# A chunked recurrence: the state advanced by one operation, and spare identity products before four steps of the join

## The chip, the cores and the metric

The kernel runs on one core of a Trainium2 chip. The metric is the device time of one execution in microseconds (us), the lower the better. The whole program is one launch; it is float32 throughout.

## The reference, cut to what matters

The program is two model blocks in a row. The change touches one stage of the second, a recurrence over 512 latent and 256 context tokens with 16 heads of width 64, run forwards and backwards. In chunks of 64 tokens, with S the state of a head (64x64), it comes to this (notation, not code of the reference):

```
per chunk:  u  = inv * (G v) + (inv * K) S        # inv: inverse of a unit triangular 64x64 matrix
            y  = R S + rb_v v + rb_u u
            S' = diag(decay) (S + T^T v + B^T u)
keys:       kk / |kk| per head          output:  (y - mean) / std per head, then gain, bias, gate
```

The inverse of each chunk's triangular matrix comes from 32x32 blocks: two diagonal blocks are inverted element by element, and joined by products of small blocks.

## The kernel before, in words

The 16 heads are worked in 8 pairs, two heads side by side in 128 columns. Each pair has 12 scan steps (768 tokens in chunks of 64); direction z=0 walks forwards and z=1 backwards in the same step. Every engine runs its own instruction list in the order in which the code is written; nothing is reordered by a planner. `plan_recurrence` only gives each product its PSUM bank, and from that come the waits: `open_(key)` makes TensorE wait until whoever last used those banks has freed them, `taken(key)` until the consumer has copied the result, `close` tells the consumer.

Beside scan step i of pair p, `beside(p, i)` issues the preparation of pair n = p + 1 and the first loads and sums of pair m = p + 2. The order on TensorE for one pair is:

- steps 0 to 3: side transposes R, K, B of pair n, the remaining joins of pair p, and at steps 2 and 3 the small blocks of pair n (`blocks_of`, L3574);
- after step 3 VectorE masks the blocks and transposes them (L2798), and GpSimd inverts the diagonal blocks element by element (`invert_blocks`, L1450 and L1451, 60 operations in a chain); meanwhile TensorE does steps 4 to 10;
- at step 10 TensorE turns the finished output of pair p - 1 (`read_out`, L3707), which GpSimd writes (L1496 to L1498) after it has inverted the blocks of pair n;
- at step 11 and behind it comes the join chain of group 0 of pair n: `join` (L3587), copied by ScalarE (L1895); `inverse` (L3598), copied (L1904, L1905); `turned_keys` (L3609), copied (L1911); then `scan_u` of step 0 of pair n (L3662).

A scan step is: `scan_u` on TensorE (L3662, L3665), two copies of u by ScalarE (L1932), the four state products with T and v and the four with B and u (L3692), and on VectorE an addition to the old state (L2830) and a multiplication by the decay (L2833), which `scan_u` of the next step waits for. The squares for the norms are 12 small ScalarE operations for the keys and 8 for the output (L1860).

Of the kernel before, what the change touches and what calls it, by code (L numbers as in the profile page):

```python
# [22 lines left out]
P = 128  # L23
# [8 lines left out]
W = 512  # L32
# [58 lines left out]
def constants():  # L91
# [49 lines left out]
    c["rw_own"] = np.stack([f % CH // SUB == 0, f % CH // SUB == 1, f // CH == 0, f // CH == 1, np.full(P, GN_EPS)], 1)  # L141
# [288 lines left out]
def plan_recurrence(plan, norm):  # L430
# [97 lines left out]
    for p in range(-1, RW_PAIRS):  # L528
        for i in range(RW_STEPS):
            if p >= 0:  # L530
                plan.add("act", "rw_u", p, i, width=2, bank=0)
                scan_states(p, i)
            beside(p, i)
# [92 lines left out]
def build(nc, a, out, debug=None):  # L626
# [255 lines left out]
    c_strict, c_incl, c_tri, c_own = n.take(2, RW_TILES, CH), n.take(2, CH), n.take(2, SUB), n.take(5)  # L882
# [19 lines left out]
    state = n.take(2, 2, 2, CH)  # L902
# [8 lines left out]
    ends, w_end = n.take(2, RW_STEPS, 2, 2), n.take(2, 2, RW_STEPS)  # L911
# [140 lines left out]

    def state_of(p, i):

        return RW_STEPS * p + i + 1
# [478 lines left out]
    def _(act):  # L1534
# [321 lines left out]
        def sums_of_squares(to, x, kept, n):  # L1856

            for i in range(n):
                t, h = divmod(i, 2)
                ins = A(kept[:, t, h * HD:(h + 1) * HD], x[:, t, h * HD:(h + 1) * HD], ACT.Square, accum_out=to[:, i:i + 1])  # L1860
            link(ins)

        def key_norms(p):
            act.wait_ge(sem("rw_keys_weighed"), p + 1)
            if p >= 1:
                act.wait_ge(sem("rw_scaled"), rw_scaled(p - 1, "T", 0))
            sums_of_squares(rw_s[:, 0:12], kk, e_pos[0], 12)
            A(rw_s[:, 12:24], rw_s[:, 0:12], ACT.Sqrt).then_inc(sem("rw_kk_norm"), 1)

        def read_out_norms(p):  # L1870
            act.wait_ge(sem("rw_y_centred"), p + 1)
            sums_of_squares(rw_s[:, 40:48], yd[1], yd[0], 8)
            A(rw_s[:, 32:40], rw_s[:, 40:48], ACT.Sqrt, scale=1.0 / HD, bias=c_own[:, 4:5]).then_inc(sem("rw_y_std"), 1)

        def side(p, kind, z):
# [8 lines left out]
            elif kind == "sum_ex":  # L1884
                A(flat(kh[p % 2][z]), ps[:, 0:TOK], ACT.Exp, scale=-1.0)
                ins = A(w_end[:, p % 2, z, :], ps[:, TOK:TOK + RW_STEPS], ACT.Exp, scale=-1.0)
# [59 lines left out]
        def beside(p, i):  # L1946
# [29 lines left out]
            elif i == 4:  # L1976
                if p >= 0:
                    turned_keys(p, 2)
                if goes_on:
                    side(n, "T", 0)  # L1980
                    side(n, "T", 1)
            elif i == 6:
                if goes_on:
                    group_values(n, 0)
                if p >= 1:
                    read_out_norms(p - 1)
                if follows:
                    key_norms(n + 1)
# [24 lines left out]
        key_norms(0)  # L2013
# [14 lines left out]
        read_out_norms(RW_PAIRS - 1)  # L2028
# [5 lines left out]
    def _(dve):  # L2034
# [709 lines left out]

        def key_scales(p):

            dve.wait_ge(sem("rw_kk_norm"), p + 1)
# [21 lines left out]

        def mask_ends(p, z):  # L2770

            taken(dve, "rw_side", p, "sum_ex", z)
            own = c_own[:, 2:4].unsqueeze(1).to_broadcast([P, RW_STEPS, 2])
            V.tensor_tensor(ends[:, p % 2, :, z, :], w_end[:, p % 2, z, :].unsqueeze(2).to_broadcast([P, RW_STEPS, 2]), own, ALU.mult)
# [50 lines left out]
        def scan_state(p, i):  # L2825
            if i + 1 == RW_STEPS:
                return
            old, new = (state[:, b % 2] for b in (i, i + 1))
            ps = two_banks(full(dve, "rw_state", p, i), CH).unsqueeze(2).to_broadcast([P, 2, 2, CH])
            ins = V.tensor_tensor(new, ps, old, ALU.add)  # L2830
            free(ins, "rw_state", p, i)
# [29 lines left out]
        def beside(p, i):  # L2861
# [34 lines left out]
            elif i == 11:  # L2896
                if goes_on:
                    zero_state(n)
# [975 lines left out]
```

## Time and profile before

| | |
|---|---|
| time before, median of 3 runs | 4438.79 us (4434.44 to 4445.06) |
| the profiled execution's own time | 4436.67 us |
| its span in the trace | 4435.4 us |
| the recurrence's eight pairs | about 3168 to 3845 us of the span |

The trace times every instruction. A float32 product of the code is two matrix instructions in the trace, each with its weight load, so 16 products of a join show as 32 records, and a transpose by the identity is one. PEclk is the clock granted to TensorE as a share of 2.4 GHz; 0.5 is 1.2 GHz, and a figure between is the mean of a stretch that had both.

### The profile page before, as it was taken

The page shows a single profiled execution, that of the slowest core. Times are in us where ns is not written, and L with a number is a line of the kernel's source. Part 1 is how long each engine was busy: PE and PEld are TensorE (multiplying, and loading weights), DVE is VectorE, ACT ScalarE, POOL GpSimd, SP SyncE. Part 2 cuts the span into 40 slices and gives each one's busy share as a digit, 9 for nine tenths or more (in the row PEclk, how much of TensorE's full clock was granted, in tenths as well). Part 3 has the DMA queues.
Part 4 walks back from the last instruction along what each step waited for, and adds up shares of the span by engine and source line. Part 5 has one row for each costly group of instructions (what it writes and reads, how often), then busy time and mean ns, then how long its engine had stood idle before and what let it go on. Part 6 is the DMA issues. An engine that isn't in the chain of part 4 may idle for free.

```text
span 4435.4 us, 75903 instructions
## 1 busy us (share of the span) xinstructions
PE 3960.7 (89%) x32251; PEld 2491.0 (56%) x32251; DVE 1445.5 (33%) x2712; ACT 1093.9 (25%) x2628; POOL 1319.2 (30%) x1294
## 2 busy tenths in 40 slices
PE   8999999998999899998899998997577676869999
PEld 7977887877888444663233333443455555433443
DVE  4333332233144221553111114214455555242223
ACT  2032111002201321551222222004244444231111
POOL 4334323333354102110011010114788768110000
PEclk9999999999999999998899999998677767889999
DMA  4254211222222212552799997225101110259999
GB/s 163 78 174 146 81 63 67 86 87 84 95 78 96 69 38 73 150 170 105 269 345 351 348 351 296 95 85 172 46 28 38 53 32 9 101 214 409 407 406 365
DMA packets 277199, 701.23 MB, mean 158 GB/s; under 512 B 27489, under 2 KB 78081, under 8 KB 276609
## 3 DMA queue, kind: packets, MB, share of 16 engines
q1 hardware_dynamic: 250608, 637.58, 38.9%
q0 software_dynamic: 26256, 58.79, 4.9%
q8 instruction: 260, 4.26, 0.4%
q14 instruction: 75, 0.61, 0.0%
HBM read 654.61 MB, written 38.93 MB: 156 GB/s over the span
## 4 chain that ended last, share of the span: by engine, by line
PE 35%; POOL 7%; DMA 5%; ACT 4%; DVE 3%; issue 3%; SPq 0%; POOLq 0%; DVEq 0%; ACTq 0%
PE banks L3397 10%; PE banks L2964 6%; PE banks L3423 4%; DMA ring<-in_moe_w 3%; PE banks L3407 3%; POOL arena L1451 3%; POOL arena L1450 2%; PE banks L3370 2%; PE banks L3431 1%; PE banks L3553 1%; ACT arena L1795 1%; PE banks L3718 1%; PE banks L3506 1%; PE banks L3574 1%; PE banks L3692 1%
## 5 line engine op out<-in xcount | busy, mean ns | idle before, releaser
L2964 PE MATMUL banks<-ring,arena 128*128 128x512 f32 x1248 | 541.8, 594 | 0.4 <-DVE arena L2510 0.4
L3005 PE MATMUL banks<-arena 128*128 128x256 f32 x2256 | 506.0, 380 | 3.6 <-DVE arena L2065 3.6
L3397 PE MATMUL banks<-ring,arena 128*64 128x512 f32 x2048 | 471.4, 600 | 13.3 <-DMA ring<-in_moe_w 8.0
L3005 PEld LDWEIGHTS banks<-arena 128*128 128x128 f32 x2256 | 435.0, 199 | 58.8 <-issue 3.1
L2964 PEld LDWEIGHTS banks<-ring,arena 128*128 128x128 f32 x1248 | 235.8, 191 | 288.8 <-issue 286.2
L3005 PE MATMUL banks<-ring,arena 128*128 128x256 f32 x1584 | 356.4, 383 | 2.2 <-DVE arena L2374 1.6
L3005 PEld LDWEIGHTS banks<-ring,arena 128*128 128x128 f32 x1584 | 314.6, 216 | 36.7 <-DVE arena L2374 2.4
L3397 PEld LDWEIGHTS banks<-ring,arena 128*64 128x64 f32 x2048 | 140.2, 137 | 326.4 <-issue 320.3
L1260 POOL TENSOR_TENSOR arena<-ring 128x1024 f32<-128x1024 f32 x47 | 117.1, 2492 | 637.3 <-PE banks L3005 621.2
L3005 PE MATMUL banks<-arena,ring 128*128 128x256 f32 x1280 | 283.0, 379 | 1.2 <-ACT arena L1647 0.7
L3423 PE MATMUL banks<-ring,arena 128*64 128x512 f32 x1024 | 259.3, 657 | 8.1 <-ACT arena L1816 7.1
L3005 PEld LDWEIGHTS banks<-arena,ring 128*128 128x128 f32 x1280 | 243.0, 190 | 35.8 <-issue 1.4
L2664 DVE TENSOR_TENSOR arena<-banks,arena 64x512 f32<-64x512 f32 x64 | 44.5, 695 | 564.9 <-ACT arena L1809 564.9
L1809 ACT ACTIVATE arena<-banks 64x512 f32<-64x512 f32 x64 | 37.7, 590 | 592.0 <-PE banks L3397 592.0
L3423 PEld LDWEIGHTS banks<-ring,arena 128*64 128x64 f32 x1024 | 81.2, 151 | 152.0 <-issue 139.3
L2637 DVE TENSOR_TENSOR arena<-arena,banks 128x512 f32<-128x512 f32 x112 | 70.7, 683 | 259.0 <-PE banks L3370 259.0
L1269 POOL TENSOR_TENSOR arena<-ring,arena 128x1024 f32<-128x1024 f32 x47 | 119.9, 2551 | 98.1 <-PE banks L3005 96.2
L2065 DVE TENSOR_TENSOR arena<-arena 128x1024 f32<-128x1024 f32 x55 | 116.3, 2114 | 87.2 <-PE banks L3005 80.7
L1582 ACT ACTIVATE arena<-banks 128x512 f32<-128x512 f32 x30 | 17.9, 597 | 488.4 <-PE banks L3005 488.4
L1795 ACT ACTIVATE arena<-banks,mod,mod_a 128x64 f32<-128x64 f32 (+1 forms) x384 | 118.0, 425 | 64.0 <-PE banks L3324 33.7
L1451 POOL TENSOR_TENSOR arena<-arena 128x30 f32<-128x30 f32 (+14 forms) x240 | 126.2, 526 | 18.8
L1450 POOL TENSOR_TENSOR arena<-arena 128x30 f32<-128x30 f32 (+14 forms) x240 | 121.0, 504 | 26.6 <-DVE arena L2798 8.5
(459 smaller groups left out, 5937.4 us busy)
## 6 DMA issues: line engine op xcount, KB each, us to landing
ring<-in_moe_w SPq DMA_DIRECT2D x768, 512.0 KB, 8.4
ring<-in_w_in SPq DMA_DIRECT2D x21, 2048.0 KB, 7.7
ring<-in_ada_w SPq DMA_DIRECT2D x12, 2048.0 KB, 8.2
ring<-in_ada_w SPq DMA_DIRECT2D x24, 1024.0 KB, 5.4
ring<-in_w_up SPq DMA_DIRECT2D x8, 2048.0 KB, 8.4
ring<-in_w_down SPq DMA_DIRECT2D x8, 2048.0 KB, 7.9
ring<-in_na_w_qkv SPq DMA_DIRECT2D x6, 2048.0 KB, 7.9
ring<-in_w_in SPq DMA_DIRECT2D x8, 1024.0 KB, 6.4
```

The lines of the kernel that those rows point to most:

```text
L1260: nc.gpsimd.tensor_tensor(s1, a21, a22, ALU.add).then_inc(sem("weights_added"), 1)
L1269: nc.gpsimd.tensor_tensor(s4, a12, s2, ALU.subtract).then_inc(sem("weights_added"), 1)
L1450: link(G.tensor_tensor(kept, Y[:, j:j + 1, j + 1:SUB].to_broadcast(shape), Y[:, 0:j, j:j + 1].to_broadcast(shape), ALU.mult))
L1451: ins = G.tensor_tensor(rest, rest, kept, ALU.subtract)
L1795: ins = A(x_chosen[:, b, 4 * half + k, lo:hi], ps[:, k, lo:hi], ACT.Identity, bias=shift, scale=scale)
L2065: V.tensor_tensor(to, x, y, ALU.subtract).then_inc(sem("tokens_added"), 1)
L2964: ins = mm(ps[:, 0:ncol], lhs(k), rhs(k), start=(k == 0 and first), stop=(k == nk - 1))
L3005: ins = mm(ps[:, HW * j:HW * (j + 1)], lhs[:, k, j, :] if len(lhs.shape) == 4 else lhs[:, k, P * j:P * (j + 1)], rhs[:, k, :], start=(star ...
L3370: ins = mm(open_("moe_add", l, e, kind, t, n), selT[rows, b, t * P:(t + 1) * P], y_l[rows, b, :], start=True, stop=True)
L3397: ins = mm(ps, x_chosen[:, b, k, 0:CAP_L], w[x][:, n * W:(n + 1) * W], start=(k == 0), stop=(k == KD - 1))
L3407: ins = mm(ps[r:r + CAP_C, :], x_chosen[:, b, k, CAP_L:SLOTS], w[:, n * W:(n + 1) * W], start=(k == 0), stop=(k == KD - 1))
L3423: ins = mm(ps, hidT[:, k, 0:CAP_L], w[:, n * W:(n + 1) * W], start=(k == 0), stop=(k == KD - 1))
```

## The change

Four things change in the recurrence, and nothing elsewhere. First, the state: TensorE adds the old state into PSUM with an identity product per direction (`keep_state`), so VectorE does one multiplication of PSUM by the decay. The state of step 0 is a broadcast zero. The half for z=1 is issued ahead of the wait for u. Second, u of both directions lies in one bank and is copied by one operation. Third, the squares are one operation for the keys and one for the output, their sums are VectorE reductions, and the roots of both are taken together. Fourth, `keep_busy` issues three products of the identity with a broadcast column, 512 wide, which nobody reads, ahead of `join`, `inverse`, `turned_keys` of group 0 and of `scan_u` of step 0.

```
+        def keep_busy(ps, n):
+            for _ in range(n):
+                mm(ps[:, 0:W], ident[:, :], c_sum[:, :, :].rearrange("p z s -> p (z s)")[:, 0:1].to_broadcast([P, W]), start=True, stop=True)
+
         def join(p, g):
-            ps = four_banks(open_("rw_x", p, g), SUB)
+            ps = open_("rw_x", p, g)
+            if g == 0:
+                keep_busy(ps, 3)
+            ps = four_banks(ps, SUB)
             pe.wait_ge(sem("rw_blocks_back"), p + 1)
...
         def inverse(p, g):
-            ps = four_banks(open_("rw_inv", p, g), CH)
+            ps = open_("rw_inv", p, g)
+            if g == 0:
+                keep_busy(ps, 3)
+            ps = four_banks(ps, CH)
             taken(pe, "rw_x", p, g)
...
         def turned_keys(p, g):
+            ps = open_("rw_tk", p, g)
+            if g == 0:
+                keep_busy(ps, 3)
             taken(pe, "rw_inv", p, g)
...
         def scan_u(p, i):
+            ps = open_("rw_u", p, i)
+            if i == 0:
+                keep_busy(ps, 3)
             taken(pe, "rw_gv", p, g)
             taken(pe, "rw_tk", p, g)
-            ps = two_banks(open_("rw_u", p, i), P)
...
-            pe.wait_ge(sem("rw_state_ready"), state_of(p, i))
-            for z, t, c, rows in scan_rows(i):
-                ins = mm(ps[rows, z, :], tkT[:, c, k, z, :], state_at(i, z), start=False, stop=True)
+            if i:
+                taken(pe, "rw_state", p, i - 1)
+                for z, t, c, rows in scan_rows(i):
+                    ins = mm(ps[rows, 0:P], tkT[:, c, k, z, :], state_at(i, z), start=False, stop=True)
...
+        def keep_state(p, i, z):
+            ps = two_banks(bank(plan["rw_state", p, i]), P)
+            mm(ps[:, z], ident[:, :], state_at(i, z), start=True, stop=False)
+            _, t, c, rows = scan_rows(i)[z]
+            for hd in range(2):
+                d = slice(hd * CH, (hd + 1) * CH)
+                mm(ps[d, z, d], th[p % 2][z][rows, t, d], RW_V[p % 2][rows, t, d], start=False, stop=False)
+
         def scan_states(p, i):
+            if goes_on:
+                keep_state(p, i, 1)
             taken(pe, "rw_u", p, i)
-                ps = two_banks(open_("rw_state", p, i), CH)
-                for x, values, first in ((th, RW_V[p % 2], True), (bh, u, False)):
+                ps = two_banks(open_("rw_state", p, i), P)
+                keep_state(p, i, 0)
...
         def scan(p, i):
-            ps = two_banks(full(act, "rw_u", p, i), P)
-            for z in range(2):
-                _, c = rw_chunk(i, z)
-                rows = slice(c * CH, (c + 1) * CH)
-                ins = A(u[rows], ps[rows, z], ACT.Copy)
-            free(ins, "rw_u", p, i)
+            free(A(u, full(act, "rw_u", p, i)[:, 0:P], ACT.Copy), "rw_u", p, i)
...
         def scan_state(p, i):
-            ins = V.tensor_tensor(new, ps, old, ALU.add)
-            V.tensor_tensor(new, new, ends[:, p % 2, i].unsqueeze(3).to_broadcast([P, 2, 2, CH]), ALU.mult).then_inc(sem("rw_state_ready"), 1)
+            ps = two_banks(full(dve, "rw_state", p, i), P)
+            ends = w_end[:, p % 3, :, i].unsqueeze(2).to_broadcast([P, 2, P])
+            free(V.tensor_tensor(state[:, (i + 1) % 2], ps, ends, ALU.mult), "rw_state", p, i)
```

The next two pieces are TensorE's list of the join chain of one pair, from the end of step 11 to `scan_u` of step 0. Here a row counts products of the code, and `psum_freed_act` is the wait that `open_` and `taken` turn into when ScalarE is the one waited for. Before, with L3587 the join, L3553 the K transposes, L3598 the inverse, L3609 the turned keys and L3662 `scan_u`:

```order
L3587 MATMUL banks<-arena 32x32 [waits psum_freed_act,rw_blocks_back]
L3587 MATMUL banks<-arena 32x32 x15
L3553 MATMUL banks<-ident,arena 128x128 [waits rw_scaled,psum_freed_act]
L3553 MATMUL banks<-ident,arena 128x128 x5
L3598 MATMUL banks<-arena,ring 64x32 [waits psum_freed_act]
L3598 MATMUL banks<-arena,ring 64x32 x15
L3609 MATMUL banks<-ring,arena 64x64 [waits psum_freed_act]
L3609 MATMUL banks<-ring,arena 64x64 x15
L3662 MATMUL banks<-arena,ring 64x64 [waits psum_freed_act]
L3662 MATMUL banks<-arena,ring 64x64 x3
```

The changed kernel's list of the same place on TensorE, in which L3568 is the spare product, L3583 the join, L3541 the transposes, L3597 the inverse, L3611 the turned keys and L3666 `scan_u`:

```order
L3568 MATMUL banks<-arena,ident 128x512 [waits psum_freed_act]
L3568 MATMUL banks<-arena,ident 128x512 x2
L3583 MATMUL banks<-arena 32x32 [waits psum_freed_act,rw_blocks_back]
L3583 MATMUL banks<-arena 32x32 x15
L3541 MATMUL banks<-ident,arena 128x128 [waits rw_scaled,psum_freed_act]
L3541 MATMUL banks<-ident,arena 128x128 x5
L3568 MATMUL banks<-arena,ident 128x512 [waits psum_freed_act]
L3568 MATMUL banks<-arena,ident 128x512 x2
L3597 MATMUL banks<-arena,ring 64x32 [waits psum_freed_act]
L3597 MATMUL banks<-arena,ring 64x32 x15
L3568 MATMUL banks<-arena,ident 128x512 [waits psum_freed_act]
L3568 MATMUL banks<-arena,ident 128x512 x2
```

Three spare products now stand ahead of each of the join, the inverse, the turned keys (and, below the piece, `scan_u`), and each three stand behind a wait of their own for the banks that they write.

The last piece is one scan step on TensorE in the changed kernel, a step below 4 with no read-out products. Before, this place held the four L3692 products with T and the four with B behind the wait for u.

```order
L3670 MATMUL banks<-arena,ring 64x128 [waits psum_freed_dve]
L3670 MATMUL banks<-arena,ring 64x128
L3690 MATMUL banks<-arena,ident 128x128
L3694 MATMUL banks<-ring,arena 64x64 x2
L3690 MATMUL banks<-arena,ident 128x128 [waits psum_freed_dve,psum_freed_act]
L3694 MATMUL banks<-ring,arena 64x64 x2
L3708 MATMUL banks<-arena 64x64 x4
```

One identity product (L3690) and two products with T moved ahead of the wait for u; a second identity product, two with T and the four with B are behind it.

## Rows read from the trace of the kernel before

**Rows 1.** The first line of the page.
```profile
span 4435.4 us, 75903 instructions
```

**Rows 2.** Busy time by stretch; PEclk is the granted clock.
```profile
core 0: us, PE busy (x) PEld busy (x) DVE busy (x) ACT busy (x) POOL busy (x), PEclk, DMA share, GB/s
...
3168.00:3845.00 677.00, 491.26 (x11059) 383.04 (x11060) 340.42 (x411) 283.61 (x901) 473.90 (x566) 0.73 0.12 37
...
3882.00:4435.00 553.00, 500.35 (x3821) 213.09 (x3821) 160.65 (x318) 108.10 (x236) 14.00 (x14) 0.96 0.91 361
```

**Rows 3.** Timeline around 3507 us: start, duration, engine, line.
```profile
3504.01 0.26 POOL L1451 TENSOR_TENSOR arena<-arena 128x30 f32<-128x30 f32 x1
...
3506.57 2.03 DVE L2807 STREAM_TRANSPOSE arena<-arena 128x1024 f32<-128x1024 f32 x1
...
3508.49 2.06 POOL L1498 TENSOR_TENSOR ring<-ring 128x512 f32<-128x512 f32 x1
...
3510.69 1.09 PE L3707 MATMUL banks<-ident,ring 128*128 128x128 f32 x4 [5.67 <-POOL ring L1498]
```

**Rows 4.** Timeline of pair 4 from its join product on.
```profile
3514.41 0.37 PE L3587 MATMUL banks<-arena 32*32 32x32 f32 x32
...
3515.40 0.85 PE L3553 MATMUL banks<-ident,arena 128*128 128x128 f32 x6 [0.62 <-ACT ring L1895]
...
3516.29 0.81 ACT L1889 ACTIVATE arena<-banks 128x768 f32<-128x768 f32 x1 [0.98 <-PE banks L3553]
...
3517.35 0.49 PE L3598 MATMUL banks<-arena,ring 32*64 32x32 f32 x32 [1.10 <-ACT arena L1889]
...
3519.08 1.14 PE L3609 MATMUL banks<-ring,arena 64*64 64x64 f32 x32 [1.23 <-ACT ring L1905]
...
3520.97 0.69 PE L3662 MATMUL banks<-arena,ring 64*64 64x64 f32 x8 [0.75 <-ACT ring L1911]
```

**Rows 5.** Weight loads of back-to-back 128x512 products, full clock.
```profile
3816.35 0.19 PEld L3718 LDWEIGHTS banks<-ring,h 128*128 128x128 f32 x1 [0.24 <-issue]
3816.78 0.19 PEld L3718 LDWEIGHTS banks<-ring,h 128*128 128x128 f32 x1 [0.24 <-issue]
```

**Rows 6.** Windows from join product to next transpose, pairs 1, 2, 4, 5, 6.
```profile
3254.90:3292.20 37.30, 24.34 (x726) 19.93 (x726) 27.57 (x25) 13.09 (x31) 27.17 (x15) 0.64 0.25 78
3340.00:3377.80 37.80, 27.25 (x734) 21.74 (x732) 26.35 (x26) 13.54 (x34) 27.75 (x15) 0.55 0.27 83
3514.40:3555.40 41.00, 26.31 (x734) 21.10 (x732) 19.87 (x21) 13.52 (x33) 25.73 (x15) 0.62 0.23 71
3604.40:3646.50 42.10, 28.91 (x734) 22.82 (x732) 21.59 (x24) 13.53 (x34) 26.11 (x15) 0.50 0.22 69
3695.30:3729.40 34.10, 23.62 (x725) 19.15 (x723) 23.88 (x24) 13.52 (x33) 26.59 (x15) 0.70 0.05 14
```

**Rows 7.** Windows of the first part of the stretches of pairs 5 and 6.
```profile
3604.40:3614.80 10.40, 6.01 (x142) 4.78 (x141) 6.24 (x6) 3.62 (x10) 9.93 (x7) 0.50 0.14 39
3695.30:3704.80 9.50, 5.04 (x140) 4.00 (x139) 6.39 (x6) 3.62 (x10) 9.11 (x6) 0.68 0.14 42
```

**Rows 8.** One line each: duration ns min/median/max, first and last start.
```profile
L1932 ACT ACTIVATE arena<-banks x192: 259/272/274, 3178.3 to 3838.1; 64x128 f32<-64x128 f32 x192
...
L2830 DVE TENSOR_TENSOR arena<-banks,arena x88: 423/425/426, 3179.7 to 3833.2; 128x256 f32<-128x256 f32 x88
...
L2833 DVE TENSOR_TENSOR arena<-arena x88: 424/522/1812, 3180.2 to 3833.7; 128x256 f32<-128x256 f32 x88
...
L1860 ACT ACTIVATE arena<-arena x96: 238/240/257, 3083.6 to 3665.2; 128x64 f32<-128x64 f32 x96
```

**Rows 9.** Two neighbouring GpSimd operations of the solve, and VectorE's.
```profile
3497.91 0.52 POOL L1451 TENSOR_TENSOR arena<-arena 128x168 f32<-128x168 f32 x1
...
3498.49 0.42 DVE L2833 TENSOR_TENSOR arena<-arena 128x256 f32<-128x256 f32 x1
...
3498.51 0.75 POOL L1450 TENSOR_TENSOR arena<-arena 128x150 f32<-128x150 f32 x1
```

More of the change, by code:

```diff
@@ L530, in plan_recurrence @@
             if p >= 0:
-                plan.add("act", "rw_u", p, i, width=2, bank=0)
+                plan.add("act", "rw_u", p, i, bank=0)
                 scan_states(p, i)
@@ L901, in build @@
     n.take(256)
-    state = n.take(2, 2, 2, CH)
+    state, no_state = n.take(2, 2, P), n.take(1).to_broadcast([P, P])
     kk_at = n.at
@@ L910, in build @@
     u = n.take(P)
-    ends, w_end = n.take(2, RW_STEPS, 2, 2), n.take(2, 2, RW_STEPS)
+    w_end = n.take(3, 2, RW_STEPS)
     bonus, products_kept, vb = n.take(2, 8), n.take(LT, P), n.take(LT, P)
@@ L1854, in flat, with squares, roots @@
             return x.rearrange("p a b -> p (a b)")
[L1856 to L1864, printed above, removed]
-            if p >= 1:
[L1866 to L1873, printed above, removed]
+        def squares(p):
+            if p + 2 < RW_PAIRS:
+                act.wait_ge(sem("rw_keys_weighed"), p + 3)
+                if p >= 0:
+                    full(act, "rw_tk", p, RW_GROUPS - 1)
+                ins = A(kh[p % 2][1], kk, ACT.Square)
+            if p >= 1:
+                act.wait_ge(sem("rw_y_centred"), p)
+                ins = A(yd[0], yd[1], ACT.Square)
+            ins.then_inc(sem("rw_squared"), 1)
+        def roots(p):
+            act.wait_ge(sem("rw_squares_summed"), p + 3)
+            if p + 2 < RW_PAIRS:
+                ins = A(rw_s[:, 12:24], rw_s[:, 0:12], ACT.Sqrt)
+            if p >= 1:
+                ins = A(rw_s[:, 32:40], rw_s[:, 40:48], ACT.Sqrt, scale=1.0 / HD, bias=c_own[:, 2:3])
+            ins.then_inc(sem("rw_roots"), 1)
         def side(p, kind, z):
@@ L1981, in beside @@
                     side(n, "T", 1)
+            elif i == 5:
+                if p >= 1 or follows:
+                    squares(p)
             elif i == 6:
@@ L2012, in _ @@
                 A(xt[:, c, half * SUB:(half + 1) * SUB], c_tri[:, 1, :], ACT.Copy)
-        key_norms(0)
+        squares(-2)
+        roots(-2)
         side(0, "sum", 0)
@@ L2027, in _ @@
         turn_out(RW_PAIRS - 2)
-        read_out_norms(RW_PAIRS - 1)
+        squares(RW_PAIRS)
+        roots(RW_PAIRS)
         turn_out(RW_PAIRS - 1)
@@ L2768, in _ @@
         scaled = [0]
[L2770 to L2774, printed above, removed]
         def sum_bonus(p):
@@ L2876, in beside @@
                 sum_bonus(n)
-            elif i == 5 and goes_on:
-                mask_g(n, 0)
+            elif i == 5:
+                if goes_on:
+                    mask_g(n, 0)
+                if p >= 1 or follows:
+                    sum_squares(p)
             elif i == 6 and goes_on:
@@ L2910, in _ @@
                 scale(0, kind, z)
-        for z in range(2):
-            mask_ends(0, z)
         for p in range(-1, RW_PAIRS):
@@ L2918, in _ @@
         centre(RW_PAIRS - 1)
+        sum_squares(RW_PAIRS)
         normalise(RW_PAIRS - 1)
@@ L3649, in state_at @@
         def state_at(i, z):
-            return state[:, i % 2, z].rearrange("p h d -> p (h d)")
+            return state[:, i % 2, z] if i else no_state
         def scan_u(p, i):
```

56 lines of the change are left out of this document (25 added, 31 removed).

## The prediction

> **What bounds the kernel now.** The page gives the span [rows 1]. The busy time by stretch comes next [rows 2]: in the 677 us of the recurrence's eight pairs TensorE is busy for 491 us at a mean granted clock of 0.73, with the DMA engines at 12%, so this stretch is neither full of matrix work nor waiting for memory. It is a cycle of waits. Behind it, the experts are loaded at a DMA share of 0.91 [rows 2]; their loads start when the recurrence has ended, so what the recurrence gains or loses arrives at the end one for one.
>
> The timeline shows the cycle. GpSimd ends its chain of small operations at 3504.27, VectorE has the blocks turned back at 3508.60, and GpSimd writes the output of an earlier pair until 3510.55; TensorE waits for that last write for 5.67 us and then turns it [rows 3]. From there TensorE leads. It passes step 11, the join chain of the next pair and steps 0 to 3, which end in the blocks that VectorE turns at 3555.4 (the end of the window of pair 4 [rows 6]). Then GpSimd takes over again, and TensorE's steps 4 to 10 run in its shadow. So of TensorE's work only the part from the turn to the blocks is on the path, some 38 to 45 us per pair. This part runs slowly: its granted clock was 0.50 to 0.70, mean 0.60 [rows 6], because TensorE had been idle before it.
>
> **The spare products.** Back-to-back 128x512 records start 0.43 us apart at full clock [rows 5]. A float32 product is two records, so one spare product takes 0.86 us, three take 2.58 us, and the four groups of a pair take 10.3 us. For eight pairs that is 83 us. What hides of it is read group by group from the order and from the join chain [rows 4].
>
> Join: its own wait is for the blocks, back at 3508.60, and TensorE comes to it at 3514.41 without any idle time [rows 3, 4]. The three products ahead of it are paid in full: 2.58 us. Only pairs 0 and 1, with no earlier output to turn, wait there for the blocks and hide them.
>
> Inverse: `open_` for its four banks waits for the last holder of each. Two of them were last held by the K transposes, whose copy is the ScalarE row that ends at 3517.10. The 1.10 us that TensorE idled before L3598 is that same wait [rows 4]. The spares stand behind `open_`, so they start when the wait is over, not in it. Paid in full: 2.58 us.
>
> Turned keys: their banks were those of the inverse, so `open_` is the wait of 1.23 us for the copy of the inverse [rows 4], and the spares again stand behind it: 2.58 us.
>
> Step 0: its bank is free long before, so here the spares do run inside the wait of 0.75 us [rows 4], and 1.83 us is left.
>
> The sum is 9.57 us per pair, 76.6 us for eight, less 5.2 us for the two joins that hide: 71.4 us at full clock. Where the clock is still at 1.2 GHz, a group takes up to 5.2 us. Pair 5 enters the chain at 0.50, pair 6 mostly at full clock [rows 7]; I take half of the pairs to pay 2 us more in their first group, 8 us in all. Bounds are 0 and 21 (all eight pairs in full).
>
> **What the clock gives back.** The same first part of the chain took 10.40 us at a clock of 0.50 and 9.50 us at 0.68 [rows 7], which is 5.0 us per unit of clock. From the mean of about 0.59 to full clock that is 2.05 us a pair, 16 us for eight. The rest of the stretch is steps 0 to 3. Whole stretches took 42.1 us at 0.50, 41.0 at 0.62, 37.8 at 0.55 and 34.1 at 0.70 [rows 6]: slopes between 9 us per unit (first to second) and 40 (first to last). They scatter because stretches also differ in stalls, and the shortest one had a DMA share of 0.05 against 0.22. I take 14 us per unit, nearer to the lower end, since it has to be shared with those, and a clock higher by 0.15 on average: the spares are some 10 us past by then, but the identity products of the state keep TensorE fuller. That is 2.1 us for seven pairs, 15 us. Together the clock gives back 31 us. Bounds: nothing, and 98 us (40 per unit, from 0.60 to 0.95, seven pairs).
>
> A rule speaks for more. The Trainium skill, TensorE: Matmul & The Clock Gate, section "What's actually happening", says that the throttled state is the default and that activity releases it; taken alone it would have the whole chain at 2.4 GHz. The rows show both levels inside this chain and no spare product yet, and they agree that idling precedes the low level. That rule's case is the first rival below.
>
> **The scan step.** One copy of u replaces two of 0.27 us [rows 8], so u comes 0.28 us earlier. Behind the wait, a second identity product of two 128-column records takes its place: six such records took 0.85 us [rows 4], so two add 0.2 to 0.3 us, while four short records moved ahead of the wait. I take zero for the 40 steps on the path (steps 11 and 0 to 3 of eight pairs). Bounds are a gain of 11 us (40 times 0.28) and a loss of 8 (40 times 0.2, at the lower clock). VectorE's second operation, 0.52 us at the median in 88 steps [rows 8], is worth nothing on TensorE's path, because the products of `beside` stand between two steps and cover it; without that cover it would be 0.5 us a step.
>
> It has an indirect worth. This operation reads two SBUF operands and its duration runs up to 1.81 us, where the addition from PSUM always takes 0.42 [rows 8]. When it meets GpSimd's chain, the GpSimd operation beside it is lengthened: 0.75 us where its larger neighbour took 0.52 [rows 9]. That is 0.23 us for five such steps of a pair and seven pairs, 8 us off a chain that is on the path. Bounds 0 and 12.
>
> **The squares.** Twenty operations of 0.24 us [rows 8] shrink to two, at steps 5 and 6, in the shadow of GpSimd's chain: worth nothing, except ahead of the first pair, 1 us. The two added reductions lie in the same shadow; if their cover were gone, they would cost some 2 us a pair.
>
> **Sum.** 71.4 + 8 - 16 - 15 + 0 - 8 - 1 = +39.4 us on the profiled execution's 4436.7 us, thus 4476.1. That execution was 2.1 us below the median of the runs shown, so I forecast 4478 us against the median. A measurement of this kernel can tell about 0.2%, 9 us, from no change.
>
> **Rivals.**
>
> *The clock pays for the spares (faster).* At 40 us per unit and 0.95 in the whole stretch, 98 us come back in seven pairs against 79 paid; with the 9 us of the other terms the sum is -28, 4411 us. For it: the shortest stretch had the highest clock. Against it: pairs 1 and 2 differ by 0.09 in clock and by 0.5 us in length [rows 6]. It decides from the point where a stretch, spares included, is shorter than now, that is, where steps 0 to 3 give back more than 7 us a pair. Chance 0.13.
>
> *It cancels.* About twice the give-back that I took, within 0.2%: chance 0.08.
>
> *The spares hide in the waits after all.* If those of 1.10 and 1.23 us covered them too, 2.3 us less is paid per pair, 19 us: 4459 us. Against it stands the order of `open_`. Chance 0.12.
>
> *The spares don't raise the clock.* They multiply by a broadcast column, and no row of this trace has such a product. Then nothing comes back and more of them run at 1.2 GHz: +70 to +140 us, 4509 to 4579. Chance 0.07.
>
> My forecast holds the remaining 0.60. Slower by over 0.2%: 0.60 + 0.12 + 0.07 = 0.79; same 0.08; faster 0.13. The range leaves out the first rival and the last: 4437 to 4512 us, which holds the case that cancels and the bounds of the first-group and scan terms on either side. The forecast's own range is 4455 to 4500.
>
> **What the profile after should show.** Spare records 0.43 us apart, 24 x 8 = 192 in all, and most at full clock; the idle time before inverse and turned keys still there, ahead of the spares and not ahead of the products; from the read-out turn to L3666 about 7 us more than now; a clock near 1.0 from the join chain on and about 0.75 later; GpSimd's chain 1 us shorter; TensorE still early at step 10. I am wrong if the spares start before ScalarE's copies end, if the stretch of steps 0 to 3 shortens by 7 us or more, or if steps 4 to 10 come out of GpSimd's shadow.

## The result and the profile after

| | before | changed |
|---|---|---|
| median us | 4438.59 (4434.44 to 4445.06, 4 runs) | 4474.7 (4463.11 to 4480.06, 4 runs) |
| profiled execution, span | 4436.67, 4435.4 | 4463.11, 4461.8 |
| first GpSimd key weighing to last output product | 800.1 | 837.7 |

The change makes the kernel slower: the ratio is 1.0076, 95% interval 1.0063 to 1.0089. The forecast was 4478 us.

The profiled execution of the changed kernel is its fastest, 11 us below the median, and its unchanged code ahead of the recurrence took 10.4 us less than in the trace before (3071.4 us against 3081.8). So the two traces are compared inside the recurrence, on the third row of the table: +37.6 us.

Windows of the changed kernel, columns as in [rows 2]:

```profile
3150.00:3872.00 722.00, 617.13 (x11558) 441.01 (x11558) 245.41 (x311) 229.15 (x543) 450.75 (x568) 0.88 0.11 35
...
3909.00:4461.00 552.00, 500.94 (x3822) 213.02 (x3821) 160.87 (x318) 107.93 (x236) 13.99 (x14) 0.96 0.91 361
```

TensorE is busier in the recurrence (85% where it was 73%) and its clock is higher (0.88 for 0.73), yet the stretch is longer. The experts' part takes 552 us as before, so the loss arrives at the end one for one.

The join chain of pair 4, timeline of the changed kernel (L3568 spare products, L3583 join, L3541 transposes, L3597 inverse, L3611 turned keys, L3666 `scan_u`). It answers to [rows 4]:

```profile
3517.89 2.85 PE L3568 MATMUL banks<-arena,ident 128*128 128x512 f32 x6
...
3520.67 0.34 PE L3583 MATMUL banks<-arena 32*32 32x32 f32 x32
...
3522.46 0.81 ACT L1885 ACTIVATE arena<-banks 128x768 f32<-128x768 f32 x1 [0.98 <-PE banks L3541]
...
3523.53 2.82 PE L3568 MATMUL banks<-arena,ident 128*128 128x512 f32 x6 [1.10 <-ACT arena L1885]
...
3526.28 0.49 PE L3597 MATMUL banks<-arena,ring 32*64 32x32 f32 x32
...
3528.02 2.82 PE L3568 MATMUL banks<-arena,ident 128*128 128x512 f32 x6 [1.25 <-ACT ring L1901]
...
3530.78 0.69 PE L3611 MATMUL banks<-ring,arena 64*64 64x64 f32 x32
```

The two waits are still there, 1.10 and 1.25 us long. They now stand ahead of the spares, and the spares follow when the wait is over. All records of the line together say the same:

```profile
L3568 PE MATMUL banks<-arena,ident x192: 592/592/1220, 3130.9 to 3804.0; 128*128 128x512 f32 x192
...
  ACT ring L1901: 20.7, 16
  ACT arena L1885: 17.1, 14
```

The last two rows are idle time that ends in a spare product (us, times). Each wait stands in them twice, once for the weight load and once for the product; the products' own share is 10.0 us in 8 waits and 7.7 us in 7. At the inverse's own line no wait for a copy is left.

The clock. Windows of the changed kernel from the join to the blocks' transpose, pairs 1 to 4 and 6, as in [rows 6]:

```profile
3243.40:3283.40 40.00, 31.92 (x763) 21.98 (x762) 17.82 (x19) 12.15 (x28) 24.78 (x15) 0.91 0.23 73
3335.20:3373.60 38.40, 31.45 (x760) 21.69 (x760) 9.62 (x15) 11.87 (x27) 20.10 (x12) 0.92 0.24 76
3424.70:3470.10 45.40, 37.23 (x763) 25.85 (x762) 9.03 (x15) 11.92 (x27) 20.56 (x13) 0.77 0.21 64
3520.70:3566.00 45.30, 37.52 (x763) 25.98 (x762) 9.42 (x15) 11.92 (x27) 20.97 (x13) 0.77 0.22 65
...
3707.40:3744.40 37.00, 29.38 (x756) 20.11 (x756) 9.31 (x14) 11.87 (x27) 20.93 (x13) 1.00 0.04 13
```

Over seven pairs the mean clock is 0.87 (before 0.60) and the mean length 41.7 us (before 38.9). The clock does come, but it doesn't stay. Here is pair 3's stretch in two parts, and the eight us ahead of the fall:

```profile
3424.70:3446.00 21.30, 16.96 (x245) 10.09 (x244) 3.06 (x3) 6.56 (x14) 20.44 (x13) 1.00 0.25 76
3446.00:3470.10 24.10, 20.27 (x522) 15.76 (x518) 5.97 (x12) 5.36 (x13) 0.12 (x1) 0.57 0.17 53
...
3438.20:3446.20 8.00, 6.58 (x126) 5.29 (x126) 3.06 (x3) 3.92 (x8) 7.68 (x5) 1.00 0.49 153
```

The chain with the spares runs at the upper level, 2.4 GHz. Eight us behind the last spare product, in step 1, the level falls to 1.2 GHz, and steps 2 and 3 run slowly. Over those eight us TensorE was 82% busy with small products and transposes, with one idle time of 1.42 us. Pairs 4 and 7 fell back seven to eight us behind their last spare product too. The stretches of pairs 3 and 4 took 45 us, those of pairs 1, 2, 5 and 6 took 37 to 40.

A scan step of the last pair, where eight output products fill every wait. Timeline of the changed kernel (L1924 copies u, L3690 adds the old state, L3694 is a product with T, L3734 an output product):

```profile
3850.98 0.28 ACT L1924 ACTIVATE arena<-banks 128x128 f32<-128x128 f32 x1 [3.76 <-PE banks L3670]
...
3851.46 0.49 PE L3690 MATMUL banks<-arena,ident 128*128 128x128 f32 x2
...
3851.88 0.33 PE L3694 MATMUL banks<-ring,arena 64*64 64x64 f32 x4
...
3852.14 0.49 PE L3690 MATMUL banks<-arena,ident 128*128 128x128 f32 x2
...
3852.56 0.27 PE L3694 MATMUL banks<-ring,arena 64*64 64x64 f32 x2
...
3853.17 3.70 PE L3734 MATMUL banks<-ring,h 128*128 128x512 f32 x8
...
3856.80 0.45 PE L3666 MATMUL banks<-arena,ring 64*64 64x64 f32 x8
...
3857.66 0.28 ACT L1924 ACTIVATE arena<-banks 128x128 f32<-128x128 f32 x1 [3.76 <-PE banks L3670]
```

The same step before the change:

```profile
3820.31 0.56 ACT L1932 ACTIVATE arena<-banks 64x128 f32<-64x128 f32 x2 [3.76 <-PE banks L3665]
...
3821.64 3.70 PE L3718 MATMUL banks<-ring,h 128*128 128x512 f32 x8
...
3825.27 0.45 PE L3662 MATMUL banks<-arena,ring 64*64 64x64 f32 x8
...
3826.13 0.56 ACT L1932 ACTIVATE arena<-banks 64x128 f32<-64x128 f32 x2 [3.81 <-PE banks L3665]
```

One step to the next takes 6.68 us where it took 5.82. The two identity products are 0.84 of it: from each pair of records to the next small product it is 0.42 us. (The wait of 0.15 us for u is gone, and the products with T, now in two parts, take about as much more.) The two records account for 0.21 of the 0.42 (a quarter of the 0.43 us of 512 columns [rows 5], twice). The other 0.2 is paid at the change of the tile's size, half of it between the first and the second record and half behind the last. Every group of long products pays it: eight records take 8 x 0.43 = 3.44 us, and the next product starts 3.63 us after their start, both before (3821.64 to 3825.27) and after. It was there to be read.

Steps 0 to 3, the ones on the path in the other pairs, are another case. Here is step 1 of pair 1 in each trace, at full clock. Before:

```profile
3271.03 0.45 PE L3662 MATMUL banks<-arena,ring 64*64 64x64 f32 x8
...
3272.60 0.34 PE L3692 MATMUL banks<-ring,arena 64*64 64x64 f32 x8 [0.75 <-ACT arena L1932]
...
3272.99 0.49 PE L3598 MATMUL banks<-arena,ring 32*64 32x32 f32 x32
```

After:

```profile
3263.56 0.45 PE L3666 MATMUL banks<-arena,ring 64*64 64x64 f32 x8
...
3265.79 0.49 PE L3597 MATMUL banks<-arena,ring 32*64 32x32 f32 x32
```

Before, TensorE waited 0.75 us for u in each of these steps; the identity product that stands ahead of the wait now fills it. From `scan_u` to the next group's product it is 2.23 us for 1.96, so such a step costs 0.27 us more. In the last pair the products that read the state (L3676 and L3680 before) had filled all but 0.15 us of that wait, and there both identity products are paid. At 1.2 GHz the price is higher in steps 0 to 3 too: the same distance in step 2 of pair 4 was 2.52 us before and is 3.40 us now, 0.87 us more, as the wait for u stayed at 0.74 us while the products took twice their time.

GpSimd's chain and VectorE's one remaining operation per step (L2827), to set beside [rows 9]:

```profile
3502.81 0.54 POOL L1447 TENSOR_TENSOR arena<-arena 128x168 f32<-128x168 f32 x1
...
3503.43 0.47 POOL L1446 TENSOR_TENSOR arena<-arena 128x150 f32<-128x150 f32 x1
...
3503.88 0.42 DVE L2827 TENSOR_TENSOR arena<-banks,arena 128x256 f32<-128x256 f32 x1 [5.50 <-PE banks L3708]
3503.98 0.48 POOL L1447 TENSOR_TENSOR arena<-arena 128x150 f32<-128x150 f32 x1
```

The 128x150 operation takes 0.47 us where it took 0.75, and the one that runs beside VectorE takes 0.48, so nothing lengthens it any more.

Where the 37.6 us come from, from the same stretches in both traces (each figure rounded by itself):

| part | measured | predicted |
|---|---|---|
| read-out turn to join, six pairs (3.5 to 7.1 us each) | +21.5 | +23.5 (six groups, and 8 for slow first groups) |
| join to blocks' transpose, pairs 0 to 6 (38.85 to 41.67) | +19.7 | +19.9 (2.8 a pair) |
| last pair, join to last output product (107.3 to 116.3) | +9.0 | about +5 |
| blocks' transpose to end of GpSimd's chain, pairs 1 to 7 (0.86 less in 1 to 6, 0.3 in 7) | -5.5 | -8 |
| first key weighing to the first pair's blocks' transpose (36.5 to 32.8) | -3.7 | -1 |
| all else | -3.6 | |

### The profile page after: what moved, and what is told of

It is laid out like the page before. It is cut to its first block, busy times and chain, and to the rows that moved or that the text cites. A ratio compares the mean times of both kernels' runs of the same rounds, so it can differ in the third digit from the quotient of the medians.

```text
span 4461.8 us, 76256 instructions
## 1 busy us (share of the span) xinstructions
PE 4082.4 (91%) x32763; PEld 2547.6 (57%) x32763; DVE 1350.3 (30%) x2617; ACT 1036.4 (23%) x2228; POOL 1290.1 (29%) x1294
## 4 chain that ended last, share of the span: by engine, by line
PE 35%; POOL 7%; DMA 6%; DVE 3%; ACT 3%; issue 2%; SPq 0%; POOLq 0%; DVEq 0%; ACTq 0%
PE banks L3385 10%; PE banks L2952 6%; DMA ring<-in_moe_w 5%; PE banks L3411 3%; POOL arena L1447 3%; POOL arena L1446 3%; PE banks L3395 3%; PE banks L3568 2%; PE banks L3358 2%; PE banks L3419 1%; PE banks L3734 1%; PE banks L3690 1%; ACT arena L1791 1%; PE banks L3494 1%; PE banks L3541 1%
## 5 line engine op out<-in xcount | busy, mean ns | idle before, releaser
L2658 DVE TENSOR_TENSOR arena<-banks,arena 64x512 f32<-64x512 f32 x64 | 44.5, 695 | 561.1 <-ACT arena L1805 561.1
L2827 DVE TENSOR_TENSOR arena<-banks,arena 128x256 f32<-128x256 f32 x88 | 37.4, 425 | 410.0 <-PE banks L3708 410.0
L1447 POOL TENSOR_TENSOR arena<-arena 128x30 f32<-128x30 f32 (+14 forms) x240 | 125.7, 524 | 18.8
```

What stands on the lines that cost most here:

```text
L1447: ins = G.tensor_tensor(rest, rest, kept, ALU.subtract)
```

## The experiments

Each gives its median over five rounds and the ratio to the kernel before on the same chip, with its 95% interval; 0.1% is 4.4 us. "Stalls" is the idle time in front of the records of the small blocks (L3562 after, L3574 before) that no releaser explains. "Over all lines" is the same sum for every line of TensorE in the recurrence: 30.7 us before, 22.5 in the changed kernel.

The first theory: the four groups cost what they take, because they stand behind the waits; the rivals are that the clock pays for them, and that the loss comes from the state step. Four kernels test this.

**e1, no spares.** The changed kernel with

```
-                keep_busy(ps, 3)
+                keep_busy(ps, 0)        # at all four places
```

> The changed kernel without its 96 spare products, all else as it is. Theory (the spares are paid in full behind their waits, the clock gives back a third of it): the terms left are the shorter GpSimd chain (-8 us), the squares (-1) and some clock from the identity products of the state (-8), so about 4421 us, between 4410 and 4435, faster than before by 0.4%. Rival (the clock pays for the spares, and the rise of 36 us comes from the identity products or the new waits): 4475 us or more. In the trace, the theory wants the idle time before inverse and turned keys as before, and a shorter distance from the read-out turn to step 0 by at least 7 us against the changed kernel.

Measured: 4434.51 us, 0.9993 (0.9981 to 1.0005). The spares thus cost 0.83% here, 37 us. That is less than expected, since the kernel without them is no faster than before. Its clock in the stretches from join to blocks' transpose is 0.69, and they last 39.9 us. One thing in its trace was in no theory, here against the kernel before (who waited, for what: us, times, longest). Before:

```profile
PE banks L3574 <- issue: 21.9, 12, 5.1
```

Without spares:

```profile
PE banks L3562 <- issue: 38.8, 15, 6.4
```

TensorE stands still for 39 us inside the small blocks, 17 us more (over all lines 40.2, 9.5 more). One of the longest of these stalls in the timeline:

```profile
3449.27 0.80 SPq L1083 DMA_DIRECT2D ring<-spill_a  x2
3455.34 0.54 PE L3562 MATMUL banks<-arena 64*32 64x32 f32 x21 [6.35 <-issue]
```

and in windows of that place:

```profile
3448.80:3455.30 6.50, 0.19 (x23) 0.10 (x10) 0.91 (x2) 0.00 (x0) 0.00 (x0) 0.63 0.59 181
3455.30:3462.00 6.70, 6.66 (x183) 5.30 (x184) 0.42 (x1) 1.73 (x5) 0.00 (x0) 0.50 0.02 6
```

But for 0.91 us of VectorE at its start no engine does anything. The loads move 181 GB/s, and when they have ended, TensorE goes on, at half clock.

The trace also shows what comes just before such a stall ends. The loading of the instruction lists is a DMA queue of its own in it, with packets of 16 KB. In the window 3448.90 to 3455.40 that queue has

```profile
q8 instruction: 1, 0.02, 0.9%
```

and this one packet lands at 3453.82; TensorE goes on 1.52 us later. In the fourteen traces there are 189 stops of over 1 us without a releaser in the recurrence (3090 to 3870 us). 179 of them (95%) end 1.1 to 1.6 us behind the landing of a packet of this queue; of moments picked at random 7% do. So in these stalls TensorE waits for its own instructions. Why a packet comes late is not shown: loads ran in many of the stalls, but in one of 2.18 us in this trace (from 3712.12) no transfer but such a packet did.

**e2, only the spares.** The kernel before, with `keep_busy(ps, 3)` at the same four places.

> The kernel before with the 96 spare products at the same four places, and nothing else of the change. Theory: +79 us for the spares, -16 in the join chain and some -8 behind it from the clock, thus about 4493 us (4480 to 4505), slower than the changed kernel, since the other parts are worth 17 us there. Rival (the clock pays for the spares): 4440 us or less. Rival (they bring no clock at all): 4510 us or more, with a granted clock in the stretches from join to blocks no higher than the 0.50 to 0.70 of before.

Measured: 4508.57 us, 1.0146 (1.0132 to 1.0161). The clock in the stretches rose from 0.60 to 0.80, so the spares do raise it by themselves, and their cost is far above what it gives back. The stalls are 44.5 us for 21.9 (over all lines 50.2 for 30.7), and this difference is more than the 16 us of the miss.

**e3, spares in the waits.** Inverse and turned keys write their spares to the bank of step 0, which is free, ahead of their own `open_`:

```
         def inverse(p, g):
+            if g == 0:
+                keep_busy(open_("rw_u", p, 0), 3)
             ps = open_("rw_inv", p, g)
-            if g == 0:
-                keep_busy(ps, 3)
```

> The changed kernel with the three spare products of the inverse and of the turned keys moved ahead of the wait for their banks, by writing them into the bank of step 0, which is free; so they run while ScalarE copies. Theory: of 2.8 us each, 1.10 and 1.23 us are hidden, 2.3 us a pair, 19 us in all: 4456 us (4450 to 4462). Rival (the place does not matter, as the wait is hidden by something else or the clock falls when the work is earlier): no change from 4475 us.

Measured: 4458.95 us, 1.0041 (1.0028 to 1.0053), 0.35% or 15.5 us less than the changed kernel. The stalls are alike (17.4 and 16.4), so the place alone is worth that. Timeline of e3, pair 4:

```profile
3518.56 0.34 PE L3583 MATMUL banks<-arena 32*32 32x32 f32 x32
...
3520.15 2.75 PE L3568 MATMUL banks<-arena,ident 128*128 128x512 f32 x6
3520.35 0.81 ACT L1885 ACTIVATE arena<-banks 128x768 f32<-128x768 f32 x1 [0.98 <-PE banks L3541]
...
3522.83 0.49 PE L3597 MATMUL banks<-arena,ring 32*64 32x32 f32 x32
...
3526.03 0.69 PE L3611 MATMUL banks<-ring,arena 64*64 64x64 f32 x32
```

The spares now start with the copy that they wait beside, and join to turned keys takes 7.5 us instead of 10.1. But a group of 2.7 us is longer than the wait: the copy ends at 3521.16 and the inverse starts at 3522.83.

**e4, one in each wait.** As e3 with one spare product instead of three at inverse, turned keys and step 0, and none at the join.

> The changed kernel with one spare product instead of three, ahead of the waits for the banks of inverse and turned keys and at step 0, and none ahead of the join. One product is 0.86 us and some 0.2 us of drain, so it fits in waits of 1.10 and 1.23 us and sticks out by 0.3 us at step 0. Theory: cost 8 x 0.3 = 2 us at full clock, up to 8 us more where the clock is low, against some clock gained; about 4417 us, within 8 us of the kernel without spares. Rival (spares are worth their time when they hide): at least 15 us below the kernel without spares.

Measured: 4421.2 us, 0.9953 (0.994 to 0.9966): faster than both kernels, and by 0.40%, 18 us, faster than no spares at all. Timeline of e4, pair 4:

```profile
3508.65 1.02 PE L3568 MATMUL banks<-arena,ident 128*128 128x512 f32 x2
3509.91 0.50 PE L3597 MATMUL banks<-arena,ring 32*64 32x32 f32 x32 [0.24 <-ACT arena L1885]
3510.34 1.13 PE L3568 MATMUL banks<-arena,ident 128*128 128x512 f32 x2
3511.65 0.69 PE L3611 MATMUL banks<-ring,arena 64*64 64x64 f32 x32 [0.18 <-ACT ring L1901]
```

A rest of each wait is left (0.24 and 0.18 us of 1.10 and 1.23), so these spares delay nothing there, and the clock in the stretches rises from 0.69 to 0.78. Over all lines the stalls are 38.9 us for 40.2.

The next three split the other edits, in which e1 had missed.

**e5, the state alone.** The kernel before with the new state and u copied whole, the old squares, no spares.

> The kernel before with the new state and the single copy of u alone: no spare products, and the squares as before. Theory (squares lie in GpSimd's shadow and are worth 1 us; the identity products of the state cost TensorE 0.87 us in a step that it fills, 6.68 against 5.82 us in the last pair, and give some clock elsewhere): within 4 us of the changed kernel without spares, that is, about 0.999 of before. Rival (the squares are what that kernel gained, the state loses): 1.002 of before or more.

Measured: 4441.77 us, 1.0007 (0.9994 to 1.0019). No gain; stalls of 39.0 us. The clock in the stretches is 0.75 where it was 0.60, so the identity products raise it too.

**e6, all but the state.** The kernel before with the squares in one piece and u copied whole:

```
-            ps = two_banks(full(act, "rw_u", p, i), P)
-            for z in range(2):
...
-                ins = A(u[rows], ps[rows, z], ACT.Copy)
+            free(A(u, full(act, "rw_u", p, i)[:, 0:P], ACT.Copy), "rw_u", p, i)
```

> The kernel before with the squares in one piece and u copied whole from one bank, with the state as before (eight products, two VectorE operations) and no spares. Theory: u comes 0.28 us earlier in 40 steps that lead, at most 11 us, less where TensorE still had products to issue; 1 us for the squares: 0.9975 to 0.999 of before, 4 to 11 us faster; the last pair's steps keep 5.82 us, GpSimd's chain keeps its 39.5 us. Rival (one copy of 128 partitions only takes away what was hidden): 1.000 of before.

Measured: 4431.56 us, 0.9978 (0.9969 to 0.9987), a small gain. Its last pair takes 104.6 us (e1: 112.8), which is where the identity products are paid. But GpSimd's chain takes 39.4 us a pair (e1: 38.9) and the clock stays at 0.62 (e1: 0.69).

**e7, e6 with one spare product in each wait**, as in e4.

> As the run with the old state, plus one spare product in each of the three waits (inverse, turned keys, step 0). Theory: the gain of the hidden spares is the clock, some 10 us as with the new state, and the old state saves 0.87 us in each filled step of the last pair (6 us) but gives back 0.7 us of GpSimd's chain a pair (5 us) and has less matrix work to hold the clock: about 0.995 of before, within 6 us of the new state with one spare in each wait. Rival (the identity products are what holds the clock, and spares without them give it only for a moment): 0.998 of before or more.

Measured: 4430.59 us, 0.9968 (0.9955 to 0.9981). With the old state the small spares are worth 0.1%, inside the intervals, though the stalls rose beside them (over all lines from 39.4 to 49.1 us); with the new state (e1 to e4) they were worth 0.4%.

The last five ask whether the stalls depend on where an instruction stands in the list. They add 128 instructions that cost nothing, in pair 0's join, where TensorE waits for GpSimd's chain (23.7 us before):

```
         def join(p, g):
...
+            if p == 0 and g == 0:
+                for _ in range(32):
+                    mm(ps[:, 0:32], ident[:, :], ident[:, 0:32], start=True, stop=True)
```

**e8, e1 with these.**

> The changed kernel without spares, plus 32 tiny products (64 records, 128 instructions) in the long wait ahead of the first pair's join. They cost nothing there; they only move everything behind them in TensorE's instruction list by 128 instructions. Theory (the stalls of 2 to 10 us a stretch inside the small blocks, in which TensorE waits for nothing that the trace shows, are its instructions coming late, so they depend on where in the list and in the transfers they fall): stalls in the blocks sum to something else than the 40 us of that kernel, by 10 us or more, and the time moves by about as much. Rival (the stalls belong to the work there): 40 us again within 5, and the same time within 4 us.

Measured: 4418.85 us, 0.9955 (0.9942 to 0.9969), 0.38% less than e1. Stalls:

```profile
PE banks L3562 <- issue: 18.5, 9, 4.1
...
PE banks L3598 <- issue: 10.5, 4, 4.0
```

The second row is the inverse, which had none in e1. So the stalls have for the most part moved to other lines: over all lines they are 34 us for 40.2, a difference of 6 us where the time differs by 17.

**e9, the changed kernel with these.**

> The changed kernel as it is, with 128 hidden instructions (32 tiny products) ahead of the first pair's join. Its stalls in the blocks are 18 us in eight stretches, near the 21 us that the kernel without spares has when shifted. Theory: it holds no more than 0 to 30 us of such stalls whatever the shift, so the time is 1.0076 of before within 0.003. Rival (its rise over before is itself an accident of position): 1.003 or less.

Measured: 4481.65 us, 1.0086 (1.0068 to 1.0103). No gain; its stalls had been low and stayed so (16.4 before, 15.9 us now). Over all lines they are 25.7 us for 22.5. Between e8 and e9 the spares cost 1.31%, 58 us, though e9 has some 8 us less of stalls over all lines.

**e10, e4 with these.**

> One spare product in each of three waits and the new state, shifted by the same 128 hidden instructions. Unshifted it had 36 us of stalls in the blocks and 0.9953 of before. Theory: the shift takes the stalls to about 20 us as it did for the kernel without spares, thus 0.992, some 4405 us, the fastest so far. Rival (the shift helps only the list in which it was tried): 0.995 or more, with stalls of 36 us or more.

Measured: 4421.73 us, 0.9961 (0.9948 to 0.9974): as e4, though the stalls fell from 33.0 to 25.8 us (over all lines from 38.9 to 36.0). Against e8 it is 0.06% slower, inside the intervals: beside the shifted kernel without spares, one spare product in each wait gains nothing.

**e11, e7 with these.**

> Old state, u whole, squares in one piece, one spare in each of three waits, shifted by 128 hidden instructions. Unshifted 0.9968 with 36 us of stalls. Theory: 10 to 15 us fewer stalls, 0.994. Rival: no change or a rise, with the stalls at 36 us or more.

Measured: 4423.77 us, 0.9957 (0.9942 to 0.9973). The stalls rose, from 31.8 to 44.2 us (over all lines from 49.1 to 52.3), and the time didn't follow.

**e12, the kernel before with these.**

> The kernel before, shifted by 128 hidden instructions, nothing else. It has 25 us of stalls in the blocks. Theory: they change by up to 10 us either way and the time with them, 0.998 to 1.003 of before. This run tells how much of any comparison here is position. Rival: the same within 2 us in both.

Measured: 4439.21 us, 0.9996 (0.9985 to 1.0006); stalls of 25.2 us for 21.9, and over all lines 30.6 for 30.7. The gain of e8 is thus not one that any kernel has from these instructions.

So the stalls in the blocks differ between 16 and 45 us from kernel to kernel, over all lines between 22 and 52. Instructions that cost nothing move them from line to line and change their whole sum by 6 us at most. In e1 they explain a part of the miss (9.5 us more of them than before); e8 comes out where e1 was expected with 6 us less of them, and what gave the other 11 us stays open. The stretches' mean clock is 0.74 there for 0.69, and a stall is idle time that the level can fall in, as it did in the window above. What the end of a stall follows is shown, a packet of the instruction queue; what makes that packet late is not, as no run here removed the loads.

Four kernels lie within each other's intervals at the fast end, between 0.9953 and 0.9961: e4, e8, e10 and e11. Which of them is best is open. All beat both kernels of the study.

## Why the prediction was right, and where its terms were not

**The spares stand behind the waits: right.** The order of `open_` decided it, and e3 shows it by the reverse: moved ahead of `open_`, the same spares cost 15.5 us less (the rival of hidden spares had 19 us for this difference).

**Their price: slightly too small.** A group takes 2.78 us, not 2.58, for the 0.2 us at the change of the tile's size. For the 30 groups that are paid that is 6 us. The first groups began in part at 1.2 GHz, as predicted, and took 2.78 to 4.19 us: 4.5 us more in pairs 1 to 7 than at full clock, where the prediction had 8. (Its working read the 0.68 of pair 6 as mostly full clock; 0.68 is the upper level for about a third of the time.) From the read-out turn to step 0 the distance grew by 10.2 us in the mean of pairs 2 to 7, where the prediction had announced about 7.

**What the clock gives back: somewhat too small.** The prediction took 4.15 us a pair. The stretch holds three groups (7.6 us, with the 0.75 us wait of step 0 taken off) and four scan steps with up to 0.27 us more each (1.1 us; step 0 has lost two products with the state and costs less), idle time without a releaser fell by 1.1 us, and the stretch grew by 2.8 us. So some 5 us a pair came back. This is a difference between two traces, not a run of its own. From the join to step 0, with the spares taken off, pairs 1 to 6 took 6.0 us where they took 7.1; the rest came back in steps 0 to 3.

The slope of 14 us per unit was read low because the windows of [rows 6] hold stalls. The idle time without a releaser in them was 3.4, 0.9, 6.5, 5.0 and 1.3 us. Without it they last 34.0, 36.9, 34.5, 37.1 and 32.8 us, at clocks of 0.64, 0.55, 0.62, 0.50 and 0.70. A straight line through these five has about 23 us per unit, and pairs 1 and 2 no longer stand out. By this slope the 0.27 of clock that was gained would be worth 6 us a pair; a part of the 0.27 is the spare products themselves, which run at the upper level. The rival in which the clock pays took 40 us per unit and a level of 0.95. The first is nearly twice this slope, and the second was 0.87, because stretches fell back to 1.2 GHz in steps 2 and 3.

The Trainium skill, TensorE: Matmul & The Clock Gate, section "What's actually happening", has the throttled state as the default and activity as what releases it. The trace agrees for the chain, 1.00 from the join to step 1. Behind it the level fell in pair 3 after eight us in which TensorE was 82% busy, and the stretch went on at 0.57.

**The scan step: the term of the sum that was mis-sized.** The prediction took zero for 40 steps, with a loss of 8 us as a bound. Its working gave 0.2 to 0.3 us for the identity product that is added behind the wait and nothing for the one ahead of it. That is what steps 1 and 3 show at full clock (0.27 us), where a wait of 0.75 us for u was there to be filled; no wait for u is left in them, so the 0.28 us by which the single copy was to bring u sooner gain nothing. The count was off: step 11 makes no state (88 operations are 11 in each of eight pairs [rows 8]), and steps 4 to 10 of the last pair, which no chain of GpSimd covers, were left out. There the wait was 0.15 us, and each of the two products costs 0.42. Steps 5 to 10 took 41.4 us where they took 34.9: at 0.86 us a step that is 5.2 of the 6.5 us, and the rest is time at the lower level.

**GpSimd's chain: right, somewhat smaller.** 0.86 us a pair less instead of 1.2, with the mechanism as predicted: the lengthened operations are gone.

The Trainium skill, SBUF — State Buffer, section "SBUF: two separate sides", says that VectorE with two SBUF inputs and a GpSimd operation that reads SBUF shut each other out while one of them runs. The trace agrees: L2833, with two such inputs, ran up to 1.81 us [rows 8], and L2827, which takes one input from PSUM, has 0.415 to 0.428 us in all 88 steps.

**The squares: worth more than 1 us.** The part ahead of the first pair became 3.7 us shorter. Of this 2.5 us lie between the first key weighing and the first operation with the norms (4.49 us for 6.95), where ScalarE's square takes 0.83 us and VectorE's sum 0.95 and twelve squares had stood, each with a readout of its sum, 3 us in all. What shortened the rest isn't shown. Whether they are worth something later isn't settled: e1 and e5 differ by 0.14% with overlapping intervals.

**The stalls** were in no term. They were 5.5 us less in the changed kernel than before, and 8.2 us less over all lines; why the instructions came sooner there stays open.

So the sum came out near (+39.4 against +37.6 in the traces) partly by luck: costs that it lacked (the 0.2 us of each group, the scan steps) stand against gains that it lacked (more from the clock, the squares, fewer stalls). The runs bracket its two halves. The spares cost 58 us from e8 to e9 and 37 from e1 to the changed kernel, where the prediction had 48. The rest of the change brings 0.45% or 20 us by e8 against the kernel before, and 3 us by e1, where it had 9.

**The rivals.** That the spares don't raise the clock is refuted by e2 (0.60 to 0.80). That the clock pays is false for groups of three (e1, e2, e9). For single products inside the waits it is not settled: they gained 18 us from e1 to e4, 4 us from e6 to e7, and lost 3 us from e8 to e10, the last two inside the intervals. None of the three shows a cost. That the loss comes from the state is false for the total (e5 1.0007), though its steps do grow.

## What to carry to other kernels

Products that only keep TensorE's clock up must lie wholly inside a wait: put them ahead of the wait instruction, on a bank that is free, and keep them shorter than the wait that the trace shows (one of 0.86 us in waits of 1.1 to 1.2 us showed no cost, and a gain between none and 18 us; three behind the wait lost 37 to 58). Price a product by the distance from its start to the start of the next product of another shape, read from the timeline, and not by its columns alone. When two windows are compared for one cause, such as the clock, take out the idle time without a releaser first: with it in, slopes between 9 and 40 us per unit were read here, and without it the windows agree on about 23. When one edit is judged by taking it out, look whether something unrelated moved with it, and count over all lines: stalls of 22 to 52 us did here, and one line's sum showed a fall of 20 us where the whole fell by 6.

## What the runs showed of the hardware that was not expected

A group of 128x128 float32 products of 128 or 512 columns between small products takes 0.2 us more than its columns at full clock, whether it has two, six or eight records (0.42, 2.78 and 3.63 us): about 0.1 us behind the first record and 0.1 behind the last.

TensorE stood idle in its densest list, 192 records in 2.7 us, for up to 6.4 us without a releaser, in one case while loads ran at 181 GB/s with a DMA share of 0.59. Of the 189 stops without a releaser of over 1 us in the recurrence of the fourteen traces, 179 ended 1.1 to 1.6 us behind the landing of a 16 KB packet of the instruction queue.

The granted clock fell from 2.4 to 1.2 GHz behind eight us in which TensorE was 82% busy with small products, the last 2.5 us of them without a pause (pair 3).
